# mLSTM layer: the output-gate and SiLU-gate projections are issued inside the recurrence of each head

### What is the reference?

```python
# phase A: one mLSTM layer, 8 heads (dk 128, dv 256)
u = jnp.einsum("bsd,de->bse", x, w_in)
qk, v, o, z, gates = jnp.split(u, ...)
qk = jax.nn.silu(_causal_depthwise_conv(qk, conv_w, conv_b))
h = _mlstm_chunkwise(qh, kh, vh, ig_h, lf_h)       # recurrence over chunks of the sequence
h = hc * lax.rsqrt(mean(hc * hc) + LN_EPS) * head_g # per head
h = jax.nn.sigmoid(o) * h * jax.nn.silu(z)
y = jnp.einsum("bse,ed->bsd", h, w_out)
x = _layernorm(ALPHA * x + y, ln_g, ln_b)
# phase B: one stick-breaking attention layer, 16 heads, its own q, z; shared k, v
```

### Which lines change?

Per head only V, Q and K run as units of their own. A generator, gates_gen, issues the O and Z matmuls four at a time into one PSUM bank (bank 4) in the order block of 512 tokens, half, gate. The recurrence pulls four pieces from it after every chunk; the first block's gates are made before the recurrence starts, and those of the last head all are. The four gate weight tiles have buffers of their own, GW0 to GW3, loaded by the GpSimd queue: two at the head's start and two once VX is written. The space for them comes from buffers of the scalar gates, which are freed. Sigmoid(o) times silu(z) is formed as z * exp(-(ln(1+exp(-o)) + ln(1+exp(-z)))): six ScalarE operations per half block, and two on GpSimd in place of one on VectorE. The chunk's score matmul moves from bank 4 to bank 0, which it shares with the HN transposes.

```diff
@@ phase_a, buffers
+                eg = contextlib.ExitStack()
+                sg = lambda name, shape, dt: eg.enter_context(nc.sbuf_tensor(name, shape, dt))
+                WG = sg("WG", [128, KC, 16], BF16)
+                PR = sg("PR", [96, 128], F32)
...
+                MROW = sg("MROW", [1, 136], F32)
@@ after the scalar gates
                 kb.op("act", lambda: A_.activation(out=DB[:], in_=PS[2][:, 128:256], func=AF.Exp), R=[("ps", 2)], W=["DB"])
                 kb.barrier()
+                eg.close()
...
@@ -443,35 +447,95 @@
                                         in_=PT[:, :].rearrange("p (a b) -> p a b", a=8)), R=["PT"], W=["VX"])
                         return ev
 
-                    def mk_ev_o(half):
-                        def ev(tb, bank):
-                            kb.op("act", lambda: A_.activation(out=SCR[0][:, 8 + tb * 512:8 + (tb + 1) * 512], in_=PS[bank][:, :],
-                                                               func=AF.Sigmoid), R=[("ps", bank)], W=["SCR0"])
-                        return ev
-
-                    def mk_ev_z(half):
-                        def ev(tb, bank):
-                            kb.op("act", lambda: A_.activation(out=SCR[1][:, tb * 512:(tb + 1) * 512], in_=PS[bank][:, :],
-                                                               func=AF.Silu), R=[("ps", bank)], W=["SCR1"])
-                            hg = PRT[:, 80 + 2 * h + half:80 + 2 * h + half + 1]
-                            kb.op("dve", lambda: V.scalar_tensor_tensor(
-                                out=GT[:, half, tb * 512:(tb + 1) * 512], in0=SCR[0][:, 8 + tb * 512:8 + (tb + 1) * 512],
-                                scalar=hg, in1=SCR[1][:, tb * 512:(tb + 1) * 512], op0=ALU.mult, op1=ALU.mult),
-                                R=["SCR0", "SCR1", "PRT"], W=["GT"])
-                        return ev
-
-                    units = [Unit(a_w_in, 4096 + h * 256, mk_ev_o(0), banksA),
-                             Unit(a_w_in, 6144 + h * 256, mk_ev_z(0), banksA),
-                             Unit(a_w_in, 4096 + h * 256 + 128, mk_ev_o(1), banksA),
-                             Unit(a_w_in, 6144 + h * 256 + 128, mk_ev_z(1), banksA),
-                             Unit(a_w_in, 2048 + h * 256, mk_ev_v(0), banksA),
+                    wv_a = a_w_in.rearrange("(c p) n -> p c n", p=128)
+                    gcols = (4096 + h * 256, 6144 + h * 256, 4096 + h * 256 + 128, 6144 + h * 256 + 128)
+
+                    def gw_load(gi, extra=()):
+                        kb.dma("pool", f"gw{gi}", GW[gi][:], wv_a[:, :, gcols[gi]:gcols[gi] + 128],
+                               R=list(extra), W=[f"GW{gi}"])
+                    gw_load(0)
+                    gw_load(1)
+
+                    units = [Unit(a_w_in, 2048 + h * 256, mk_ev_v(0), banksA),
                              Unit(a_w_in, 2048 + h * 256 + 128, mk_ev_v(1), banksA),
                              Unit(a_w_in, h * 128, ev_q, banksA),
                              Unit(a_w_in, 1024 + h * 128, ev_k, banksA)]
-                    run_units(units[:6], XT, "XT")
+                    run_units(units[:2], XT, "XT")
+                    gw_load(2, ["VX"])
+                    gw_load(3, ["VX"])
                     kb.op("pool", lambda: G.memset(SCR[0][:, 0:3], 0.0), W=["SCR0"])
                     kb.op("pool", lambda: G.memset(SCR[1][:, 2048:2056], 0.0), W=["SCR1"])
-                    run_units(units[6:], XT, "XT")
+                    run_units(units[2:], XT, "XT")
+                    kb.op("pool", lambda: G.memset(SCR[0][:, 0:3], 0.0), W=["SCR0"])
+                    kb.op("pool", lambda: G.memset(SCR[1][:, 2048:2056], 0.0), W=["SCR1"])
+
+                    GO = [SCR[0][:, 8:520], SCR[0][:, 1544:2056]]
+                    GZ = [SCR[0][:, 520:1032], SCR[1][:, 0:512]]
+                    GWf = [SCR[0][:, 1032:1544], SCR[1][:, 512:1024]]
+                    gco = [["SCR0"], ["SCR0"]]
+                    gcz = [["SCR0"], ["SCR1"]]
+                    gcw = [["SCR0"], ["SCR1"]]
+
+                    def gates_gen():
+                        for tb in range(4):
+                            for half in range(2):
+                                pp = (tb * 2 + half) % 2
+                                ko, kz, kw = ("GO", pp), ("GZ", pp), ("GWf", pp)
+                                hg = PRT[:, 80 + 2 * h + half:80 + 2 * h + half + 1]
+                                for which in range(2):
+                                    gw = GW[2 * half + which]
+                                    for c in range(KC):
+                                        kb.op("pe", lambda: P_.matmul(PS[4][:, :], lhsT=gw[:, c, :],
+                                                                      rhs=XT[:, c, tb * 512:(tb + 1) * 512],
+                                                                      start=(c == 0), stop=(c == KC - 1)),
+                                              R=[f"GW{2 * half + which}", "XT"], W=[("ps", 4)], inc=(c == KC - 1))
+                                        if c % 4 == 3:
+                                            yield None
+                                    if which == 0:
+                                        kb.op("act", lambda: A_.activation(out=GO[pp], in_=PS[4][:, :], func=AF.Exp, scale=-1.0),
+                                              R=[("ps", 4)] + gco[pp], W=[ko])
+                                    else:
+                                        kb.op("act", lambda: A_.activation(out=GZ[pp], in_=PS[4][:, :], func=AF.Copy, scale=hg),
+                                              R=[("ps", 4), "PRT"] + gcz[pp], W=[kz])
+                                        kb.op("act", lambda: A_.activation(out=GWf[pp], in_=PS[4][:, :], func=AF.Exp, scale=-1.0),
+                                              R=[("ps", 4)] + gcw[pp], W=[kw])
+                                kb.op("act", lambda: A_.activation(out=GO[pp], in_=GO[pp], func=AF.Ln, bias=1.0, scale=1.0),
+                                      R=[ko] + gco[pp], W=[ko])
+                                kb.op("act", lambda: A_.activation(out=GWf[pp], in_=GWf[pp], func=AF.Ln, bias=1.0, scale=1.0),
+                                      R=[kw] + gcw[pp], W=[kw])
+                                kb.op("pool", lambda: G.tensor_tensor(out=GO[pp], in0=GO[pp], in1=GWf[pp], op=ALU.add),
+                                      R=[ko, kw] + gco[pp] + gcw[pp], W=[ko])
+                                yield None
+                                kb.op("act", lambda: A_.activation(out=GO[pp], in_=GO[pp], func=AF.Exp, scale=-1.0),
+                                      R=[ko] + gco[pp], W=[ko])
+                                kb.op("pool", lambda: G.tensor_tensor(out=GT[:, half, tb * 512:(tb + 1) * 512], in0=GZ[pp],
+                                                                      in1=GO[pp], op=ALU.mult),
+                                      R=[kz, ko] + gco[pp] + gcz[pp], W=[("GT", tb)])
+                                yield None
+                            yield ("blk", tb)
+
+                    ggen = [gates_gen()]
+                    gdone = [-1]
+
+                    def gpull(n):
+                        for _ in range(n):
+                            if ggen[0] is None:
+                                return
+                            try:
+                                tok = next(ggen[0])
+                            except StopIteration:
+                                ggen[0] = None
+                                return
+                            if tok is not None:
+                                gdone[0] = tok[1]
+
+                    def gneed(tb):
+                        while gdone[0] < tb and ggen[0] is not None:
+                            gpull(1)
+
+                    gneed(0)
+                    if h == NH_A - 1:
+                        gneed(3)
 
                     _chk("proj%d" % h)
                     if h == NH_A - 1:
@@ -482,11 +546,11 @@
                         col = t * 8 + h
                         tsl = slice(t * 128, (t + 1) * 128)
                         wcol = WW[:, col:col + 1]
-                        kb.op("pe", lambda: P_.matmul(PS[4][:, 0:128], lhsT=KT[:, tsl], rhs=QT[:, tsl], start=True, stop=True),
-                              R=["KT", "QT"], W=[("ps", 4)])
-                        kb.op("dve", lambda: V.scalar_tensor_tensor(out=STM[p][:], in0=PS[4][:, 0:128], scalar=wcol, in1=MASKC[:],
+                        kb.op("pe", lambda: P_.matmul(PS[0][:, 0:128], lhsT=KT[:, tsl], rhs=QT[:, tsl], start=True, stop=True),
+                              R=["KT", "QT"], W=[("ps", 0)])
+                        kb.op("dve", lambda: V.scalar_tensor_tensor(out=STM[p][:], in0=PS[0][:, 0:128], scalar=wcol, in1=MASKC[:],
                                                                     op0=ALU.mult, op1=ALU.mult),
-                              R=[("ps", 4), "WW", "MASKC"], W=[f"STM{p}"])
```

(35 more changed lines are left out.)

### What does the profiler show before the change?

The page is one execution under the profiler, slowest core; times in us unless marked ns, Lnnn a source line. Parts: engine busy times, 40 slices in busy tenths (PEclk is TensorE's granted clock), DMA queues, the critical chain, the costliest instruction groups (busy, mean ns, idle before and its releaser), DMA issues.

```text
span 4577.0 us, 50733 instructions; the slowest of 8 cores (4340.1 to 4577.0 us)
## 1 busy us (share of the span) xinstructions
PE 3287.9 (72%) x14650; PEld 1464.5 (32%) x14916; DVE 1568.8 (34%) x3343; ACT 1562.2 (34%) x3094; POOL 521.5 (11%) x708
## 2 busy tenths in 40 slices
PE   4656555575757576688577888777777777776887
PEld 4222222232323233333333333333333333332233
DVE  2041321514243333456413333333333333322355
ACT  1122221313132223210115555555555555554500
POOL 0000000000000000022101111111111111111122
PEclk7777767686868687889889999999999999988899
DMA  4744757353627463643531111111111111114233
GB/s 148 25 22 18 20 7 22 14 26 13 31 11 28 11 27 14 65 134 135 179 64 19 12 17 19 19 19 19 19 19 19 19 19 15 19 17 65 71 129 129
DMA packets 297723, 192.14 MB, mean 42 GB/s; under 512 B 268176, under 2 KB 284656, under 8 KB 284656
## 3 DMA queue, kind: packets, MB, share of 16 engines
q0 software_dynamic: 282768, 83.96, 30.7%
q1 hardware_dynamic: 14688, 104.92, 6.3%
HBM read 239.26 MB, written 33.55 MB: 60 GB/s over the span
## 4 chain that ended last, share of the span: by engine, by line
PE 43%; DMA 18%; DVE 15%; issue 9%; ACT 9%; POOL 3%; DVEq 1%; another core or an unknown queue 1%; ACTq 0%; POOLq 0%; SPq 0%
PE PS L659 20%; DMA WB<-a_w_in 12%; PE PS L231 11%; PE PS L727 3%; POOL SCR L289 3%; DVE SCR L412 3%; DMA WB<-kv_w 3%; PE PS L737 2%; PE PS L702 2%; DVE STATS L278 2%; DVE SCR L275 2%; ACT SCR L704 2%; ACT SCR L729 2%; PE PS L719 2%; ACT SP L706 1%
## 5 line engine op out<-in xcount | busy, mean ns | idle before, releaser
L231 PE MATMUL PS<-XT,WB 128*128 128x512 bf16 x4008 | 949.1, 398 | 319.3 <-DMA WB<-a_w_in 303.8
L659 PE MATMUL PS<-XT,WB 128*128 128x512 bf16 x4016 | 990.4, 390 | 199.9 <-DMA WB<-kv_w 193.9
L231 PEld LDWEIGHTS PS<-XT,WB 128*128 128x128 bf16 x4096 | 414.1, 102 | 848.3 <-issue 414.5
L731 DVE TENSOR_TENSOR AT<-SCR 128x512 bf16<-128x512 f32 (+3 forms) x640 | 392.3, 613 | 839.0 <-ACT SCR L729 784.5
L659 PEld LDWEIGHTS PS<-XT,WB 128*128 128x128 bf16 x4096 | 404.4, 100 | 680.2 <-issue 254.7
L729 ACT ACTIVATE SCR<-PS 128x512 f32<-128x512 f32 (+3 forms) x640 | 341.2, 533 | 612.2 <-PE PS L727 350.7
L270 PE MATMUL PS<-XT,HT 128*128 128x512 bf16 x2006 | 450.4, 383 | 46.4 <-DVE SCR L275 40.7
L704 ACT ACTIVATE SCR<-PS 128x512 f32<-128x512 f32 (+3 forms) x640 | 339.2, 530 | 195.2 <-PE PS L702 187.8
L706 ACT ACTIVATE SP<-SCR 128x512 bf16<-128x512 f32 (+3 forms) x640 | 362.8, 567 | 60.1 <-ACT SCR L704 1.9
L727 PE MATMUL PS<-SP,NTRI 128*128 128x512 bf16 (+3 forms) x623 | 217.6, 349 | 120.2 <-POOL SP L710 28.4
L270 PEld LDWEIGHTS PS<-XT,HT 128*128 128x128 bf16 x2048 | 199.9, 98 | 296.7 <-issue 65.5
(11 more groups left out here) (124 smaller groups left out, 2733.7 us busy)
## 6 DMA issues: line engine op xcount, KB each, us to landing
SCR<-x SPq DMA_DIRECT2D x32, 1024.0 KB, 5.9
WB<-a_w_in POOLq DMA_DIRECT2D x64, 512.0 KB, 22.3
y<-SCR SPq DMA_DIRECT2D x32, 1024.0 KB, 3.9
SCR<-y SPq DMA_DIRECT2D x32, 1024.0 KB, 4.9
WB<-kv_w POOLq DMA_DIRECT2D x32, 512.0 KB, 7.2
WB<-b_w_in POOLq DMA_DIRECT2D x32, 512.0 KB, 8.3
XT<-a_w_out POOLq DMA_DIRECT2D x4, 2048.0 KB, 14.9
XT<-b_w_out POOLq DMA_DIRECT2D x4, 2048.0 KB, 14.3
```

Source lines behind the costliest of these rows:

```text
L231: kb.op("pe", lambda: P_.matmul(PS[bank][:, :], lhsT=WB[u.slot][:, c, :], rhs=src[:, c, tb * 512:(tb + 1) * 512], start=(c == 0), stop=(c ...
L659: kb.op("pe", lambda: P_.matmul(PS[bank][:, :], lhsT=WB[u.slot][:, c, :], rhs=XT[:, c, tb * 512:(tb + 1) * 512], start=(c == 0), stop=(c = ...
L731: kb.op("dve", lambda: V.tensor_tensor(out=AT[ai][:, fs], in0=E[i][:, fs], in1=X[xi][:, fs], op=ALU.mult), R=[f"E{i}", f"X{xi}"], W=[f"AT{ ...
```

### How fast was the old version?

| | |
|---|---|
| time, median of 2 runs | 4573.55 us (4535.88 and 4611.22) |
| profiled execution: time, span | 4578.67 us, 4577.0 us |
| spans of the 8 cores | 4340.1 to 4577.0 us |
| TensorE busy | 3287.9 us (72%) |
| VectorE, ScalarE busy | 1568.8 us (34%), 1562.2 us (34%) |
| GpSimd busy | 521.5 us (11%) |
| mean granted TensorE clock, slowest core | 0.852 |

### What was predicted before the run?

The prediction took each head's serial path (183 us) plus exposed weight loads (70 us) as the bound: period about 250 us, +21 over some 229, +145 over seven interleaved heads, giving 4700 us, range 4520 to 4880.

### Faster or slower?

The kernel now needs 14.1% more time.

| | before | after |
|---|---|---|
| median of all runs | 4583.99 us (10 runs) | 5383.54 us (11 runs) |
| ratio, 95% interval | | 1.1405 [1.1346, 1.1464] |
| span, profiled execution | 4577.0 us | 5152.1 us |
| TensorE's wait for a_w_in's projection weights | 303.8 us | 795.5 us |
| TensorE's wait for ScalarE in the gate matmuls | 0.9 us | 277.2 us |

In about half of the executions of the changed kernel the cores of one die have a lower granted clock and the run is 4 to 6% longer; ratios, and the times named from here on, are of the others (5165 to 5196 us for the changed kernel).

The account below looks back on a forecast made before the run.

Parts of the forecast that it names:

- the wait before V: At a head's start, TensorE waits for V's weights; four loads were to take 60 us, leaving 25 us exposed.
- Its 60: The next head's two GW loads and V's two loads at an estimated 15 us each: 60 us together.
- overlap of 35 us: The part of the 60 us of loads before V expected to be hidden, starting near chunk 12: 35 us.
- estimate of 15 us a load: Time for a projection weight load to land in the changed kernel, put at 15 us because fewer overlap across cores.
- The wait before Q: GW2, GW3, then Q's load issued only once VX is complete: 45 us of exposed loading before Q in each head.
- The serial path: One head's recurrence plus separate projection units, without load waits: from 55 + 8 x 15.5 = 179 to 105 + 5 x 15.5 = 183 us.
- Chunks with gates: Recurrence chunk with 13 gate matmuls, little overlap: nearly 3.4 plus 3.1, about 6.2 us; sixteen make 99, with the drain 105.
- three projection units fewer: Gate projections moved into the recurrence: 192 matmuls, 46 us, leave each head's serial part; eight units become five.
- some 10 us of other waits: Waits in each head of the kernel before, besides those for weights: some 10 us.
- the 38 for weights: TensorE's wait for projection weights in the kernel before: 303.8 us in all, 38 per head, expected to become 70.
- the forecast growth of 145 us: Total growth expected: head period from some 229 to about 250 us, +21, over seven interleaved heads.
- The way to the other side: Loads landing in 8 us, gate matmuls filling TensorE's idle time at full clock: period near 205 us; faster by over 2%, chance 0.15.

### Why the direction was right and the size wrong

The prediction was 4700 us, with a range from 4520 to 4880 and a chance of 0.60 for slower by over 2%. The changed kernel took 5165 to 5196 us, 14% more than the kernel before: the direction was right, for the reason that the prediction gave (longer waits for weights), and the size was not.

**Main cause: weights are loaded too late.** In the traces TensorE's wait for the projection weights rises from 303.8 to 795.5 us, 492 of the 583 us by which the last recurrence comes later. With nothing changed but the order of the loads, and the interleaving kept, the kernel took 4676 to 4705 us, and waited 399.8 us for weights. With V's loads alone moved it took 4895 to 4905. So the cause is shown and not only read from the waits. (The first of these two orders isn't that of the kernel before: it also issues Q's load earlier than that one did.)

**How it arises.** GpSimd issues the loads, in the order of its program. The change puts gate arithmetic into that same order, so the next head's loads can't be issued before the last gate product: 1337.88 us in the head shown, right behind a GpSimd product that ended at 1337.94, while the V matmuls were ready at 1344 and started at 1445.47. The DMA engines idle through the whole recurrence (share 0.00 in the window 1250 to 1300) and are full (1.07) while every compute engine waits. V's loads stand behind two gate loads that aren't needed until some 110 us after V's matmuls have started, and Q's behind two more and a wait for VX of 140 us.

**The step that failed: the wait before V, predicted 25 us a head, measured 53.** The prediction had the next head's loads start near chunk 12, when the first gate buffers come free, so that of four loads at 15 us only 60 - 35 = 25 us showed. Its 60 was nearly right: 53 us of wait and 6 hidden are 59. What failed is the overlap of 35 us. The buffers did come free where it said; in the head shown ScalarE reads the last result made with them here:

```profile
1313.92 0.60 ACT L500 ACTIVATE SCR<-PS 128x512 f32<-128x512 f32 x1
```

But the loads were issued 24 us later, at 1337.88, behind all GpSimd operations of the gates, and only some 6 us of them lie under the recurrence; in the other heads the distances are the same. The prediction followed the buffers and not the program order of GpSimd. 370 us over heads 2 to 8 are the 53. Its estimate of 15 us a load lay between rows of 22.3 and 7.2 us. V's first weights are the third load, and 40 to 54 us of wait and 6 hidden make 15 to 20 a load in six of the heads; in one it was 36 (101.5 us of wait).

**The wait before Q: predicted 45 us, measured 35** (247 us over seven heads). This step, three loads in a row behind VX, was right and a little too dear. V and Q together: 88 us a head against the predicted 70.

**The serial path: predicted 179 to 183 us, a growth of 4 us a head.** Chunks with gates were put at 6.2 us and came every 5.95 us (89.3 us for 15 of them, 1238.91 to 1328.21), so that term was good. (Its 3.4 us a chunk for the kernel before are 3.15 in the trace, which changes little.) But the stretch between two recurrences shrank too little. With the weights of the first head kept throughout, which takes the loads out of the comparison, it fell from 144 to some 112 us, 32 less, where three projection units fewer had been priced at 46. The head period grew from 188.6 to 202.9 us over six periods, 14 us and not 4. And the last head was left out: all its gates are made before its recurrence, and the period in front of it is 261.4 us against 187.7, 74 more; its recurrence is 17 us longer as well (60.1 against 43.4), with the scores in a shared bank. Seven periods and the last recurrence come to 176 us where 28 were forecast.

**A slip in the sum and a term left out.** The prediction named some 10 us of other waits beside the 38 for weights, and then left them out of the new period: 183 + 70 + 10 is 263, not 250. And it counted seven head periods alone. The first head, whose V waits behind two gate loads with nothing to hide them, reaches its recurrence 84 us later (392.4 against 308.0).

Added up, the misses are 195 us for V, -68 for Q, 70 for the slip, 148 for the serial path and 84 for the first head: 429 of the 438 us between the forecast growth of 145 us and the 583 by which the last STM record came later.

The way to the other side that the prediction named, 4390 us with loads of 8 us and gate matmuls at full clock in TensorE's idle time, came true only in its second half: a mean clock of 0.93 was granted, but gate loads landed after 29.5 us in the median.

**Where the gain of the interleaving went.** It was real. With the weights of the first head reused throughout, making all gates before the recurrence took 4713 to 4719 us and interleaving them 4538 to 4557: some 165 us gained. Against the kernel before with reused weights (4305 us) that leaves it some 240 us behind, of which 126 are the first head's loads. What used up the gain is read from the traces. One bank takes all gate matmuls, so each group of 16 waits for ScalarE to empty it: 277.2 us in the changed kernel (186.0 and 91.2), where the four rotating banks of before cost 0.9. Not all of that is new. The waits of TensorE before, and in the changed kernel (us in total, times, longest):

```profile
PE PS L485 <- ACT KT L415: 91.1, 8, 12.2
```

```profile
PE PS L488 <- ACT SCR L495: 186.0, 64, 11.9
```

Before, the first score matmul of each head waited some 12 us for ScalarE to finish K (KT). In the changed kernel the second group of gate matmuls waits as long in the same place, eight times 11.6 to 12.0 us, 95 in all, because ScalarE empties the bank only after K. Some 180 us are new. And the scores now share bank 0 with HN's transposes. The kernel before has its VectorE STM records, one a chunk, at this distance (start in us, us):

```profile
563.64 0.34 DVE L487 SCALAR_TENSOR_TENSOR STM<-PS,WW,MASKC 128x128 bf16<-128x128 f32 x1
...
566.79 0.34 DVE L487 SCALAR_TENSOR_TENSOR STM<-PS,WW,MASKC 128x128 bf16<-128x128 f32 x1
...
569.94 0.34 DVE L487 SCALAR_TENSOR_TENSOR STM<-PS,WW,MASKC 128x128 bf16<-128x128 f32 x1
```

That is 3.15 us a chunk in the middle of a head, against 4.34 with the shared bank and no gates between. From a head's first to its last STM it is some 44 us against 60, 130 us over eight heads. No run gave the scores back their bank or the gates a second one, so these two costs are read from waits and intervals, and their share in the interleaved kernel isn't shown.

**The rival explanation** was that the interleaved recurrence itself was the loss. As the main cause it falls: with nothing interleaved the kernel still took 5077 to 5081 us, and without reloads interleaving was the faster order.

### What carries over to other kernels?

An engine that issues transfers is a queue as well: before arithmetic is put on it, look at which loads stand behind that arithmetic and behind its waits. When compute is moved under a stage in which the DMA engines were idle, the loads have to move with it, in the order in which they are needed; here moving them alone brought back about 485 of 600 us. Count the head that isn't interleaved and the one that comes first with their own terms. And price the helper buffers that make interleaving possible: one accumulation bank and one shared bank show waits and longer chunks of the size of the overlap's gain. A wait with a new name need not be new: look whether the same engine waited as long in the same place before.

### What did the runs show of the hardware?

The time of a 512 KB load varied in one kernel far more than expected. In the changed kernel the DMA engines' share was 1.07 at 16 GB/s between 1350 and 1400 us, while four loads took some 107 us; the four loads issued at 1483 and 1485 us were done some 48 us later, with a share of 0.94 at 43 GB/s between 1480 and 1526. The loads of phase B, also 512 KB and from the same queue, landed after 6.8 us (kv_w). A full DMA share is thus no measure here of what is moved. Whether other cores' loads or the layout of a_w_in are behind this wasn't tried.

TensorE's granted clock changed with its work within the head: 0.50, the lower level, in the recurrence before (VectorE busy 38.3 of 50 us, TensorE 24.0), a mean of 0.93 between the two levels with gate matmuls between the chunks (32.4 of 50 us), 0.50 in the stretch without any matmul, and 1.00 in 10 us windows of the projections (1465 to 1475, 1536 to 1546). The higher clock in the recurrence didn't bring back the wait that followed.
